# A two-layer decoder trunk on one core: both layers in one program, the entry norm at the evacuation, residual and result in pieces

## What was changed

The loop over layers is unrolled in the program text, inside one block, so that no barrier and no clearing of semaphores lies between the layers; the semaphores count on (`of` adds the counts of the layers before). The slabs of both layers form one stream. The rope steps move from a block ahead of the layers to VectorE's and ScalarE's programs behind the scaling of the first layer's input. The input is loaded in four pieces behind the first slab; the constants follow the first four slabs, but for the ones.

The first tiles of a layer (`small` and `gdn0` to `gdn2` in the first layer, `small`, `gdn0` and `gdn1` in the second) are computed from `x` times the norm weight, without the rsqrt factor, and VectorE multiplies the factor in as it evacuates them. After them `hH` and `hL` are written again, now with the factor. In the second layer the unscaled `hH`, `hL` and the sum of squares are built tile by tile as each tile of the residual is finished by the down products of the first. The result is stored in eight pieces, each behind its last addition. The diff, cut:

```diff
+ALL = NAMES * DEPTH
+LATE = [3, 2]
...
-        with nc.Fori(0, DEPTH) as layer:
-            with nc.Block() as block:
-                    sp.dma_start(pack[:, :], a_pack[layer]).then_inc(q["pack_loaded"], 16)
+            @block.sync
+            def _(sp):
+                sp.dma_start(pack[:, 0:KT], a_pack[0, :, 0:KT]).then_inc(x_loaded[0], 16)
+                sp.dma_start(raw[:, 0].rearrange("p k c -> p (k c)")[:, 0:KT * 20], a_w[0, :, 0:KT * 20])\
+                  .then_inc(slab_loaded[0], 16)
+                sp.dma_start(raw[:, 1], a_w[1].rearrange("p (k c) -> p k c", k=KT)).then_inc(slab_loaded[1], 16)
+                for n in range(4):
+                    sp.dma_start(xT[:, 2 * n:2 * n + 2, :], a_x[:, 2 * n:2 * n + 2, :]).then_inc(x_loaded[n], 16)
+                sp.dma_start(const[:, 0:P], a_const[:, 0:P]).then_inc(x_loaded[3], 16)
+                for s in range(RING):
+                    sp.wait_ge(slab_taken[s], 1)
+                    sp.dma_start(raw[:, s], a_w[RING + s].rearrange("p (k c) -> p k c", k=KT)).then_inc(slab_loaded[s], 16)
+                sp.dma_start(const[:, P:NCK], a_const[:, P:NCK]).then_inc(s_const, 16)
+                sp.dma_start(cosT[:, :].bitcast(I32), a_pos).then_inc(s_const, 16)
...
+                of = nth(DEPTH - 1)
+                for dt in range(KT):
+                    sp.wait_ge(*of("dn_taken", dt + 1))
+                    sp.dma_start(a_out[:, dt, :], xT[:, dt, :]).then_inc(s_out, 16)
...
+                for layer in range(DEPTH):
+                    of, slabs = nth(layer), SLABS[layer]
...
-                    for k in range(1, KT, 2):
-                        pe.wait_ge(q["sq_pair"], k // 2 + 1)
-                        last = mm(PS[6][:, :], ones, hs[:, k, :], start=(k == 1), stop=(k == KT - 1))
-                    last.then_inc(q["ss_ps"], 1)
...
+                        if k == (3 if layer else KT - 1):
+                            pe.wait_ge(*of("sq_sum", KT - 1))
+                            mm(PS[5][:, :], ones, sq_acc, start=True, stop=True).then_inc(q["ss_ps"], 1)
                     for i, (name, _) in enumerate(FIRST):
+                        if 0 < i < LATE[layer]:
...
+                                elif i == LATE[layer] - 1:
+                                    last.then_inc(q["h_free"], 1)
+                        elif i == LATE[layer]:
...
+                                pe.wait_ge(*of("h_ready", KT + k + 1))
+                                last = mm3(b[:, :], parts(w, ALLP, k), parts(h2p, ALLP, k), k == 0, k == KT - 1)
...
+                    def late_tile(k, of):
+                        act(hH[:, k, :], xT[:, k, :], ACT.Copy, scale=prm("an")[:, k:k + 1]).then_inc(q["h_high"], 1)
+                        if k >= 2:
+                            a.wait_ge(*of("sq_sum", max(k - 2, 1)))
+                        act(sq[:, k % 2, :], xT[:, k, :], ACT.Square).then_inc(q["sq_ready"], 1)
+                    if layer == 0:
+                        high_to(RING)
+                        for k in range(KT):
+                            a.wait_ge(x_loaded[k // 2], 32 if k // 2 in (0, 3) else 16)
+                            late_tile(k, of)
...
                     for k in range(KT):
-                        a.wait_ge(q["h_tmp"], k + 1)
+                        a.wait_ge(*of("h_tmp", k + 1))
+                        if k < KT - 1:
+                            a.wait_ge(*of("h_free", k + 1))
                         act(hH[:, k, :], hs[:, k, :], ACT.Copy).then_inc(q["h_high"], 1)
...
+                    if layer == 0:
+                        act(sinT[:, :], rope_sin, ACT.Sin)
+                        act(cosT[:, :], rope_cos, ACT.Sin, bias=TWO_PI / 4, scale=-1.0)
...
-                    act(smT[0:20, :], stream("small")[0:20, :], ACT.Copy).then_inc(q["proj_taken"], 1)
...
+                        if layer + 1 < DEPTH:
+                            a.wait_ge(*of("dn_taken", dt + 1))
+                            late_tile(dt, nxt)
...
+                    def late_low(k, of):
+                        v.wait_ge(*of("h_high", k + 1))
+                        stt(hL[:, k, :], xT[:, k, :], prm("an")[:, k:k + 1], hH[:, k, :].bitcast(F32), M, SU)\
+                            .then_inc(q["h_ready"], 1)
+                        if k:
+                            v.wait_ge(*of("sq_ready", k + 1))
+                            tt_(sq_acc, sq[:, k % 2, :], sq_acc if k > 1 else sq[:, 0, :], A_).then_inc(q["sq_sum"], 1)
+                    def late_out(n):
...
+                            tt_(pjt[name], PS[n % 2][:, :], rs1, M).then_inc(q["proj_taken"], 1)
+                    behind = 4 if layer else 1
                     for k in range(KT):
                         stt(hs[:, k, :], xT[:, k, :], prm("an")[:, k:k + 1], rs1, M, M).then_inc(q["h_tmp"], 1)
+                        if k == 3 and layer:
+                            late_out(0)
+                            late_out(1)
+                        if k >= behind:
+                            normed_low(k - behind)
...
+                    if layer == 0:
+                        v.wait_ge(s_const, 32)
+                        step(v.tensor_copy(rope_cos, cosT[:, :].bitcast(I32)))
+                        step(ts(rope_sin, rope_cos, cst("freq"), None, M))
...
                         tt_(xT[:, dt, :], xT[:, dt, :], PS[DOWN[dt]][:, :], A_).then_inc(q["dn_taken"], 1)
+                        if layer + 1 < DEPTH:
+                            late_low(dt, nth(layer + 1))
...
-                sp.dma_start(a_out, xT[:, :, :]).then_inc(s_x, 16)
-                sp.wait_ge(s_x, 32)
+                sp.wait_ge(s_out, 16 * KT)
```

More of the change, by code:

```diff
@@ L137 @@
     SLAB[_n] = _i
-ORD = [sum(n not in RAW for n in NAMES[:i]) for i in range(NSLAB + 1)]
+ALL = NAMES * DEPTH
+NALL = len(ALL)
+SLABS = [{n: layer * NSLAB + i for n, i in SLAB.items()} for layer in range(DEPTH)]
+ORD = [sum(n not in RAW for n in ALL[:i]) for i in range(NALL + 1)]
 POOL_END = SLAB["br3"]
+DOWN = [6, 7, 0, 1, 2, 3, 6, 7]
+LATE = [3, 2]
 def last_slab(unit):
-    return SLAB["sbv1" if FILLERS[unit] == "sbv" else FILLERS[unit]]
+    return "sbv1" if FILLERS[unit] == "sbv" else FILLERS[unit]
 def ahead(i):
     end = i + 1
-    while end < NSLAB and ORD[end] - ORD[i + 1] < SPLIT:
-        if NAMES[end] not in RAW and end >= 2 and end - 2 > i and NAMES[end - 2] in RAW:
+    while end < NALL and ORD[end] - ORD[i + 1] < SPLIT:
+        if ALL[end] not in RAW and end >= 2 and end - 2 > i and ALL[end - 2] in RAW:
             break
@@ L300, in program, with nth @@
             fg_tanh ga_ready hid_tmp hid_high hid_ready dn_taken""".split()}
+        def nth(layer):
+            return lambda name, n: (q[name], layer * PER_LAYER[name] + n)
         pjt = {n: pj[:, TI[n], :] for n in KEPT}
@@ L416, in program, with _ @@
         fb = crot_flat[:, 512:1536].rearrange("p (a s) -> p a s", a=2)
-        with nc.Fori(0, DEPTH) as layer:
-            with nc.Block() as block:
-                @block.sync
-                def _(sp):
-                    sp.dma_start(pack[:, :], a_pack[layer]).then_inc(q["pack_loaded"], 16)
-                    for s in range(RING):
[L426 to L436, removed]
+        with nc.Block() as block:
+            @block.sync
[12 more added lines that the diff above has]
+                sp.dma_start(cosT[:, :].bitcast(I32), a_pos).then_inc(s_const, 16)
+                sp.dma_start(pack[:, KT:NPK], a_pack[0, :, KT:NPK]).then_inc(q["pack_loaded"], 16)
+                with sp.Fori(2, NALL // RING) as r:
+                    for s in range(RING):
+                        sp.wait_ge(slab_taken[s], r)
+                        sp.dma_start(raw[:, s], a_w[r * RING + s].rearrange("p (k c) -> p k c", k=KT))\
+                          .then_inc(slab_loaded[s], 16)
+                of = nth(DEPTH - 1)
+                for dt in range(KT):
+                    sp.wait_ge(*of("dn_taken", dt + 1))
+                    sp.dma_start(a_out[:, dt, :], xT[:, dt, :]).then_inc(s_out, 16)
+                for s in range(RING):
+                    sp.wait_ge(slab_loaded[s], 16 * (NALL // RING))
+            @block.tensor
+            def _(pe):
+                for layer in range(DEPTH):
+                    of, slabs = nth(layer), SLABS[layer]
@@ L437, in _ @@
                     mm = nc.tensor.matmul
-                    used = [0]
+                    used = [layer * NSLAB]
                     def raw_slab(name):
-                        i = SLAB[name]
+                        i = slabs[name]
                         assert i == used[0] and name in RAW, (name, i, used[0])
@@ L978, in _ @@
                             last.then_inc(q["slab_done"], 1)
-                    assert used[0] == NSLAB
-                @block.scalar
-                def _(a):
-                    act = nc.scalar.activation
-                    chain = [0]
+                    assert used[0] == (layer + 1) * NSLAB
+            @block.scalar
+            def _(a):
```

(168 more changed lines are left out.)

598 lines of the change are left out of this document (301 added, 297 removed).

## The computation

```python
for l in range(DEPTH):                        # DEPTH = 2
    h = rms_norm(x, attn_norm[l])             # x * rsqrt(mean(x*x) + 1e-6) * w
    proj = h @ w_in[l]                        # one projection, its columns shared among four mixers
    (nsa_q, nsa_kv, nsa_g, s5_u, gdn_qkv, gdn_a, gdn_b, gdn_z, sb_qkv, merge_logits) = split(proj)
    o = nsa(...), s5(...), gdn(...), stickbreaking(...)      # each (512, 256)
    gates = sigmoid(merge_logits)
    x = x + sum_m(gates[m] * (o[m] @ w_branch[l, m])) @ w_out[l]
    x = x + swiglu_ffn(rms_norm(x, ffn_norm[l]), w_gate[l], w_up[l], w_down[l])
return x
```

## Where the time went without the edit

| what | value |
|---|---|
| median of three runs | 2216.49 us |
| the profiled execution | 2215.63 us, span 2213.8 us |
| busy: TensorE, VectorE, ScalarE, GpSimd | 93%, 54%, 34%, 24% |
| TensorE busy in 0 to 27.38 us | 5.62 us |
| TensorE busy in 27.38 to 55 us, granted clock | 24.61 us, 0.88 |
| TensorE busy in 1100 to 1130 us, granted clock | 15.95 us, 0.72 |
| one GpSimd split of a weight slab | 2.40 to 2.48 us |
| one 256 KB store of a gate tile, issue to landing | 2.4 us |

### Its profile

The page is one execution under the profiler, slowest core; times in us unless marked ns, Lnnn a source line. Parts: engine busy times, 40 slices in busy tenths (PEclk is TensorE's granted clock), DMA queues, the critical chain, the costliest instruction groups (busy, mean ns, idle before and its releaser), DMA issues. The chain is left out here.

```text
span 2213.8 us, 25834 instructions
## 1 busy us (share of the span) xinstructions
PE 2059.3 (93%) x10096; PEld 1651.2 (75%) x10096; DVE 1196.2 (54%) x1657; ACT 759.8 (34%) x1149; POOL 540.4 (24%) x304
## 2 busy tenths in 40 slices
PE   5998988899999999999979989889999999999998
PEld 3778977667777888888747879666577778888886
DVE  6635569764447555542266264796633575555421
ACT  5442231264335422222154422313642343322221
POOL 2435028523116000000034340484131240000000
PEclk9999989999989999999989999999999899999999
DMA  5221011222134233223242210113121442222332
GB/s 216 91 91 49 15 53 58 90 68 72 58 114 171 85 99 101 96 95 105 67 171 86 77 48 20 55 65 100 58 72 48 149 141 91 100 95 95 105 97 94
DMA packets 55124, 196.98 MB, mean 89 GB/s; under 512 B 6112, under 2 KB 6112, under 8 KB 52576
## 3 DMA queue, kind: packets, MB, share of 16 engines
q1 hardware_dynamic: 41184, 153.41, 21.1%
q10 hardware_dynamic: 13824, 41.95, 4.9%
HBM read 176.46 MB, written 18.87 MB: 88 GB/s over the span
## 5 line engine op out<-in xcount | busy, mean ns | idle before, releaser
L464 PE MATMUL bank<-hH,wH 128*128 128x512 f32 (+1 forms) x1536 | 617.5, 402 | 30.4 <-POOL wL L1878 14.9
L465 PE MATMUL bank<-hL,wH 128*128 128x512 f32 (+1 forms) x1536 | 605.7, 394 | 0.0
L466 PE MATMUL bank<-hH,wL 128*128 128x512 f32 (+1 forms) x1536 | 605.3, 394 | 0.0
L1878 POOL TENSOR_TENSOR wL<-raw,wH 128x1024 fp32r<-128x1024 f32 x114 | 282.2, 2480 | 1156.8 <-ACT wH L1013 1156.6
L1013 ACT ACTIVATE wH<-raw 128x1024 fp32r<-128x1024 f32 x276 | 289.6, 1051 | 295.8 <-PE bank L466 234.8
L464 PEld LDWEIGHTS bank<-hH,wH 128*128 128x128 f32 (+1 forms) x1536 | 291.9, 190 | 109.7 <-issue 30.1
L1331 DVE TENSOR_TENSOR wL<-raw,wH 128x1024 fp32r<-128x1024 f32 x162 | 214.2, 1322 | 253.0 <-ACT wH L1013 253.0
L466 PEld LDWEIGHTS bank<-hH,wL 128*128 128x128 f32 (+1 forms) x1536 | 291.0, 189 | 65.0 <-issue 1.1
L465 PEld LDWEIGHTS bank<-hL,wH 128*128 128x128 f32 (+1 forms) x1536 | 291.5, 190 | 62.1 <-issue 2.1
L1016 ACT ACTIVATE gst<-bank 128x512 f32<-128x512 f32 x64 | 38.2, 597 | 351.3 <-PE bank L466 351.3
L466 PE MATMUL bank<-hidH,wL 128*128 128x512 f32 x352 | 140.4, 399 | 0.0
(11 more groups left out here) (394 smaller groups left out, 2988.0 us busy)
## 6 DMA issues: line engine op xcount, KB each, us to landing
raw<-weights SPq DMA_DIRECT2D x280, 512.0 KB, 3.5
gates<-gst ACTq DMA_DIRECT2D x64, 256.0 KB, 2.4
gload<-gates ACTq DMA_DIRECT2D x16, 1024.0 KB, 7.5
arena<-weights ACTq DMA_DIRECT2D x10, 512.0 KB, 9.0
xT<-x SPq DMA_DIRECT2D x1, 2048.0 KB, 9.8
pj<-weights ACTq DMA_DIRECT2D x4, 512.0 KB, 4.0
out<-xT SPq DMA_DIRECT2D x1, 2048.0 KB, 6.3
const<-constants SPq DMA_DIRECT2D x1, 1180.5 KB, 5.2
```

What stands on the lines that cost most here:

```text
L464: mm(out, a[0], b[0], start=start, stop=False)
L465: mm(out, a[0], b[1], start=False, stop=False)
L466: return mm(out, a[1], b[0], start=False, stop=stop)
L1878: tt_(wL[:, ORD[i] % SPLIT], raw[:, i % RING], wH[:, ORD[i] % SPLIT].bitcast(F32), SU)\
```

## A guess before measuring

TensorE, 93% of the span, was taken as the bound, so gains lie only where it stands still: layer boundary 20, entry 13, end 5, in sum 38 us; 2216.5 - 38 = 2178.5, predicted 2178 us, range 2167 to 2191.

## Timing with the edit

New time over old: 0.9953, so close to no change.

The changed kernel takes 2206.86 us (median of five runs, 2204.06 to 2207.65) against 2216.49 us: ratio 0.9953, interval 0.994 to 0.9967. It is faster, by 10 us where 38 were forecast. Its profiled execution took 2207.65 us with a span of 2205.9 us; TensorE is busy 2062.5 us of it (2059.3 before).

What follows compares the result with a forecast made beforehand.

Steps and rivals of the forecast that it cites:

- ScalarE evacuates the fourth slab only behind the trigonometry: First layer's entry: the rope steps now follow the scaling, so this evacuation comes later; 5 us lost.
- for the second it took off 2 us: Second layer: VectorE starts its S5 constants later against TensorE; idle time absorbs most of that, 2 us lost.
- the forecast's losses, with all its later waits: First layer: 5 us at the fourth slab, 1 on later waits; second: 3 us for scaling, 2 for VectorE's later constants.
- The 17 us of VectorE's idle time: VectorE's idle time before its tanh products, 17 us, was to absorb most of its lateness with the S5 constants.
- The rope was taken as about 6 us of VectorE: First layer's entry: the rope steps, about 6 us of VectorE, now come after the scaling.
- counted the clock as a gain: Gap between the layers: about 2 us of matmuls at the lower clock (granted 0.72) would go.
- The start was put near 8.5 us: Entry: GpSimd's 2.4 us split sets the start of the first slab product, near 8.5 us; 19 us gained, net 13.
- The gap between the layers: Second layer's entry: nearly all of 20.1 us goes, with a 3 us ScalarE wait and about 2 us of slow matmuls; net 20.
- The scaled tiles came late: Second layer: scaling eight tiles, about 1.45 us each on VectorE, comes later than TensorE wants it; 3 us lost.
- The end: End of the span: one 256 KB piece follows the last addition in place of 2 MB behind a barrier; net 5 us gained.
- The strongest way to a slower kernel: VectorE's lag makes ScalarE hold back TensorE through both GDN stages, more than all gains: 2222 us; slower had chance 0.02.

## Afterwards

### Why the prediction was wrong

The forecast was 2178 us, a gain of 38; the kernel took 2206.86, a gain of 10.

**The main cause, and the step that failed.** The prediction saw that ScalarE evacuates the fourth slab only behind the trigonometry and priced that at 5 us in the first layer, and for the second it took off 2 us because VectorE's idle time would absorb most of its lateness. In the first layer the mechanism was right and the term too small; in the second the idle time did not absorb the lateness. TensorE stopped for 12.4 us up to 64.5 us and for 7.1 us up to 1152 us, before a bank that ScalarE had not emptied. Over six tiles at each entry, from the turning of the `small` tile (four 20x20 products) to the first product of the compression blocks, 21.8 us were lost in the first layer and 11.4 in the second, where the forecast's losses, with all its later waits, were 6 and 5. With evacuations of the entry put ahead of ScalarE's waits, together with the weight splits that follow them, and nothing else changed, the kernel took 2181.36 us: 25.5 us less, of the 28 us by which the gain fell short. Some 20 us of them came back ahead of the two first compression products, and that much the order of ScalarE's program is shown to cost. The other 7 lie in the long stretches behind, where the cause is open (below).

Three things made the terms too small:

- Two waits, not one, lay ahead of the evacuation. Besides the S5 constants (9.4 us) ScalarE waited for the small inputs of the decay gates (3.1 us), which VectorE computes last of that chain, and loaded three function tables of 1.28 us around the waits. With two evacuations put ahead of both waits the stop came back as 7.4 us at the next evacuation, which still stood behind both; with that one ahead of the second wait it was 1.2 us.
- The 17 us of VectorE's idle time lie behind the convolutions. They cover the convolutions' lateness, and there TensorE indeed did not stop; they do nothing for a result that ScalarE waits for in front of an evacuation earlier on.
- The rope was taken as about 6 us of VectorE; it took 9.2 us (42.59 to 51.82). Its first two steps took 2.42 and 2.48 us, where the same shapes had taken 0.43 and 0.49 us in the kernel before, with GpSimd idle. Now GpSimd was splitting two weight slabs, from 42.38 to 47.25 us. The Trainium skill, "SBUF — State Buffer", section "Who interferes with whom", says that VectorE's casts and `tensor_scalar` steps can run in a mode that shares a pair of ports with GpSimd, and that whichever issues first then holds the pair for its whole instruction while the other blocks. This trace agrees: the two steps take as long as the two splits beside them, and the second step ends at 47.53 us, 0.3 us behind the second split. How much of the loss hangs on the rope was run: with the rope left out, and ScalarE's order as it was, the stop fell from 12.4 to 8.9 us and the kernel to 2194.97 us; of the 13.5 us between the two profiles 5.5 lie ahead of the first compression product.

**The clock behind the stops.** From 64 to 70 us, after TensorE had stood still for 12.4 us, the granted clock was 0.54; matmuls then start 0.43 us apart, at the level of 1.2 GHz, where they start 0.23 apart at 2.4 GHz. The twelve matmuls behind the stop of 12.4 us thus cost about 2 us more, an estimate from these spacings, and the prediction, which counted the clock as a gain, had no such term.

**The long stretches behind.** From the first compression product to the last down product the two layers took 7.2 and 2.6 us more than before, which nothing in the prediction provided for. TensorE's waits from 300 to 640 us are nearly the same in both traces, group by group (the longest group, on GpSimd's S5 sums, 11.2 us in each), and one stretch of the first layer, 541 to 570 us before and 548 to 579 us after, was granted 0.94 in place of 1.00. With the evacuations first the two stretches took 2.4 and 0.3 us more than before. They differ by some us from one variant to the next, and so hide what an edit at the entries does: two evacuations moved, then a third, then that of `kcvc` shortened the kernel by 18, 0 and 9 us, and the two entries together by 7.0, 9.0 and 3.8. The difference goes largely with the clock. By the traces' clock record TensorE was at the lower level for 71.7 us of the first layer's long stretch, 54.6 before, and for 61.4 us of the second's, 54.6 before; with the evacuations first it was 58.0 and 61.4 us, so that this time alone does not account for every difference. One and the same kernel, with two evacuations first and the rope left out, took 2184.78 us in a run with a mean granted clock of 0.972 and 2196.41 us in one with 0.967. Which matmuls fall on the lower clock, and why, was not tied down by a run: this part stays open.

**What held.** The start was put near 8.5 us, where GpSimd's first full split would end, and came at 9.62, released by VectorE's first low part, which ran into that split and took 2.0 us in place of 0.74; that the start lay so near the forecast is partly luck. The gap between the layers went as forecast: 24.1 us were gained up to the turning of `small`, where the gap, the former wait for ScalarE and the slow matmuls had been put at about 25 together. The scaled tiles came late by 3 us or less in each layer, as priced for the second. The end gained 5.8 us against 5. The strongest way to a slower kernel named just this mechanism, ScalarE holding back TensorE through VectorE's lateness, but as a case apart, with a chance of 0.02 for slower; a part of it was the likely case.

On ScalarE's order the Trainium skill says, in "PSUM — Partial Sum Buffer", section "Engine vs sequencer instructions", that ScalarE's queue is a strict FIFO; the trace agrees, with a bank full since about 43 us and emptied at 63.8.

### What to carry to other kernels

When a change lets the bottleneck engine start earlier, list for each helper engine everything that stands in its program ahead of the first buffer it must free, with the engine that each waits for; idle time further on in those engines is no reserve for these waits. Put evacuations ahead of waits for side results. When a moved evacuation brings no time, look for the next one behind the same wait before blaming the engine that is waited for, and read the gain from the stretch that the edit touches: a third evacuation moved gave nothing in the time of the whole kernel and 9.0 us at the two entries.

### What the runs showed of the hardware

VectorE's 128x512 type cast took 2.42 us beside GpSimd's splits and 0.43 us without them. In the run with the rope left out a 128x128 copy to bfloat16 did the same: 2.32 us beside a split, 0.23 us alone before.
